# Own token rows moved to the front of each block, in a hybrid attention block on eight cores

### What does this kernel compute?

```python
h = rms_norm(x, ln_pre_mix)
z = h @ w_in + b_in
(c_q, c_kv, k_r, fq, fk, fv, f_logit, ga_logit, gb_logit) = split(z)
# mixer A: low-rank q and kv, rotary part of 32 shared by the heads, d = 64 + 32
q_mla = [q_nope, rope(q_rot)];  k_mla = [k_nope, rope(k_r)]
o_mla = causal_attention(q_mla, k_mla, v_mla, 96 ** -0.5)
# mixer B: the logit gets the cumulative log of a forget gate, F_t - F_s
F = cumsum(log_sigmoid(f_logit))
o_fox = causal_attention(fq, fk, fv, 64 ** -0.5, F)
merged = sigmoid(ga_logit) * (o_mla @ w_o_mla) + sigmoid(gb_logit) * (o_fox @ w_o_fox)
x = x + rms_norm(merged @ w_out, ln_post_mix)
h2 = rms_norm(x, ln_pre_mlp)
x = x + rms_norm(square(relu(h2 @ w_ff1)) @ w_ff2, ln_post_mlp)
```

### What was edited?

The host permutes the rows of each block of 128 tokens so that the core's own 32 come first; mask, positions and the triangle of the cumulative sum (`triP`, now loaded) are permuted with them. The own stages are gone from the sequence: GpSimd copies the first 32 columns of each transposed tile into `hTo`, and the query and gate steps read that. In the merged list the query and gate steps of a block alternate one for one with the steps of the next chunk; the last block's stand at the end. Values are stored and loaded by head pairs, and attention goes pair by pair, a piece of 2048 keys for both heads in turn. Weight casts wait for the TensorE instruction listed last before them (`pace`). The end of the merged work moves from 0.97 to 0.92, 0.95 and 0.97 of the attention block (`PH_END`). Rotary tables are made one block ahead. Several rings are shortened to make room: xn 3 to 2, kst 6 to 5, cq and sgst 2 to 1; `rtmp` shares the memory of `qtmp`.

```diff
+PH_END = (0, 0.92, 0.95, 0.97)
...
-    Vf = dscr("Vf", [8, 128, 64 * 65], BF16).ap()
-    Vm = dscr("Vm", [8, 128, 64 * 65], BF16).ap()
+    Vf = dscr("Vf", [4, 128, 64 * 130], BF16).ap()
+    Vm = dscr("Vm", [4, 128, 64 * 130], BF16).ap()
...
-        NQ = 3
+        NVV = 2
+        NQ = 4
         KT = sbX("KT", [96, NKV, 2048], BF16)
-        VV = sbX("VV", [128, NKV, 1040], BF16)
+        VV = sbX("VV", [128, NVV, 2080], BF16)
...
-        pieces = [(j, u, q) for j in range(4) for u in range(16) for q in range(j + 1)]
+        pieces = [(j, pr, q, a) for j in range(4) for pr in range(8) for q in range(j + 1) for a in range(2)]
...
+        def q_slot(j, pr, a):
+            return (2 * (j * 8 + pr) + a) % NQ
...
+            if a == 0:
+                vs = (k // 2) % NVV
+                Vs, tV = (Vm, t_Vm) if mixer == 0 else (Vf, t_Vf)
+                P.dma("sp", lambda e: e.dma_start(out=VV[:, vs, :], in_=Vs[pr % 4, :, q * 2080:(q + 1) * 2080]), [tV[q]], [v_toks[vs]])
...
         def pv():
-            j, u, grp, pt_, pttok, first, last = infl.pop(0)
-            mixer, h = units[u]
-            if first:
-                o_ring[0] += 1
-                cur_o[0] = o_ring[0] % 2
-            ok = cur_o[0]
-            otok = oa_toks[ok]
+            j, pr, q, a, grp, pt_, pttok, first, last = infl.pop(0)
+            mixer, h = pr // 4, 2 * (pr % 4) + a
+            u = mixer * 8 + h
+            otok = oa_toks[a]
+            pn = piece_no[(j, pr, q, a)]
+            vs = (pn // 2) % NVV
...
+                    vo = ((kb % 16) * 2 + a) * 65
+                    P.op("pe", lambda e: e.matmul(OA[a][0:65, c0:c0 + N], lhsT=VV[:, vs, vo:vo + 65], rhs=PT[:, pt_, off:off + N],
                                                   start=st_, stop=sp_), [pttok, v_toks[vs]], [otok], n=N)
...
+            for pr in range(8):
+                for q in range(j + 1):
+                    groups = piece_groups(j, q)
+                    for a in range(2):
+                        for gi, grp in enumerate(groups):
+                            cols = sum(b[2] for bank in grp for b in bank)
+
+                            def step(pr=pr, q=q, a=a, grp=grp, first=(q == 0 and gi == 0), last=(q == j and gi == len(groups) - 1)):
+                                qk_exp(j, pr, q, a, grp, first, last)
+                                if len(infl) > LAG:
+                                    pv()
+                            out.append((2 * cols / 2.4, step))
...
-        xn = sbY("xn", [128, 3, D], BF16)
-        xn_ring = Ring(3)
+        xn = sbY("xn", [128, 2, D], BF16)
+        xn_ring = Ring(2)
...
-        seq = []
-        for k in range(4):
-            seq += [4 * k, 4 * k + 1, 4 * k + 2, 4 * k + 3, 16 + k]
+        hTo = sbY("hTo", [128, 8, 512], BF16)
+        t_hTo = Tok()
...
+        def own_cols(c, t):
+            fst = c % 4 == 0 and t == 0
+            P.op("pool", lambda e: e.tensor_copy(out=hTo[:, :, (c % 4) * 128 + t * 32:(c % 4) * 128 + (t + 1) * 32], in_=hT[:, c % 2, :, t * 128:t * 128 + 32]),
+                 [hT_toks[c % 2][t]], ([t_hTo] if fst else []), ([] if fst else [t_hTo]), n=256)
+
+        def pace():
+            tk = Tok()
+            for i in reversed(P.ins):
+                if i.eng == "pe":
+                    tk.writers.append(i)
+                    break
+            return [tk]
...
-        pref = [lambda: wload(wcq[:].rearrange("p a b -> p (a b)"), w_cq_h.ap(), t_wcq)]
-        pref += [lambda m=m: wload(wfq[:, m].rearrange("p a b -> p (a b)"), w_fq_h.ap()[m], t_wfq[m]) for m in range(4)]
...
+        cq = sbY("cq", [128, 1, 256], F32)
         NEG = 1
-        cq_ring = Ring(2)
+        cq_ring = Ring(1)
...
-        sgst = sbY("sgst", [128, 2, 1024], BF16)
-        sgst_ring = Ring(2)
+        sgst = sbY("sgst", [128, 1, 1024], BF16)
+        sgst_ring = Ring(1)
...
-        def q_slots(p):
-            k = seq[p] - 16
-            hs = p % 2
+        def q_steps(k):
...
-                    P.op("pe", lambda e: e.matmul(yp, lhsT=wfq[:, m, fc, :], rhs=hT[:, hs, fc, :], start=(fc == 0), stop=(fc == 7)), hTr + [t_wfq[m]], [ytk])
+                    P.op("pe", lambda e: e.matmul(yp, lhsT=wfq[:, m, fc, :], rhs=hTo[:, fc, :], start=(fc == 0), stop=(fc == 7)), [t_hTo, t_wfq[m]], [ytk])
...
-            s1, s2, s3 = [[(G_, lambda g=g: gate(g)) for g in range(*r)] for r in ((0, 5), (5, 10), (10, 16))]
-            return [s0, s1, s2, s3]
+            return s0, [(G_, lambda g=g: gate(g)) for g in range(16)]
...
-        def rope_rest(k):
-            if k < 3:
-                rope_pool(csb[:, 16 * k + 16:16 * k + 32, :], t_csb[k + 1], 16 * k + 16)
-            elif k == 3:
-                rope_pool(cso[:], t_cso, 64)
-            else:
-                P.op("act", lambda e: e.activation(out=csb[:, 16:64, :], in_=csb[:, 16:64, :], func=AF.Sin), t_csb[1:4], t_csb[1:4], n=1536)
-                P.op("act", lambda e: e.activation(out=cso[:], in_=cso[:], func=AF.Sin), [t_cso], [t_cso], n=512)
+        def rope_next(k):
+            rope_pool(csb[:, k % 2], t_csb[k % 2], 16 * k)
+            P.op("act", lambda e: e.activation(out=csb[:, k % 2], in_=csb[:, k % 2], func=AF.Sin), [t_csb[k % 2]], [t_csb[k % 2]], n=512)
+
+        def rope_own():
+            rope_pool(cso[:], t_cso, 64)
+            P.op("act", lambda e: e.activation(out=cso[:], in_=cso[:], func=AF.Sin), [t_cso], [t_cso], n=512)
...
+        qst = [q_steps(k) for k in range(4)]
+
         def y_steps(p):
-            slots = chunk_slots(p) if seq[p] < 16 else q_slots(p)
+            slots = chunk_slots(p)
+            k, r = p // 4, p % 4
             out = []
             for t in range(4):
-                if p + 1 < 20:
+                if p + 1 < 16:
                     out.append((0.0, lambda t=t: sA_normA(p + 1, t)))
                 out += slots[t]
-                if p + 1 < 20:
+                if p + 1 < 16:
                     out.append((0.5, lambda t=t: sA_normB(p + 1, t)))
-                if p + 2 < 20:
+                if p + 2 < 16:
                     out.append((0.0, lambda t=t: sA_load(p + 2, t)))
-                if p == 1:
-                    out.append((0.0, lambda t=t: rope_rest(t)))
-                if p == 2 and t == 0:
-                    out.append((0.0, lambda: rope_rest(4)))
                 if p < 6:
                     out.append((0.0, lambda: emit_pref(pref, 1 if p < 2 else 2)))
-                elif p >= 10:
+                elif p >= 8:
                     out.append((0.0, lambda: emit_pref(pref2, 1)))
+            if p == 1:
+                out.append((0.0, rope_own))
+            if r == 2 and k < 3:
+                out.append((0.0, lambda: rope_next(k + 1)))
             return out
 
         yl = []
         marks = []
-        for p in range(20):
-            st_ = y_steps(p)
-            if seq[p] >= 16:
-                n0 = next(i for i, s_ in enumerate(st_) if s_[0] == 1.75 and i > 16)
-                marks.append(len(yl) + n0)
-            yl += st_
+        for p in range(16):
+            own = [(0.0, lambda t=t, p=p: own_cols(p, t)) for t in range(4)]
+            if p % 4 or p == 0:
+                yl += y_steps(p) + own
+                continue
+            qs_, gs_ = qst[p // 4 - 1]
+            last = qs_[-1]
+            for x in [x for pair in itertools.zip_longest(qs_ + gs_, y_steps(p)) for x in pair if x is not None]:
+                yl.append(x)
+                if x is last:
+                    marks.append(len(yl))
+            yl += own
+        qs_, gs_ = qst[3]
+        yl += qs_ + gs_
         for _, st_ in yl[:marks[0]]:
...
-            merge(x_steps(k - 1), yl[marks[k - 1]:(marks[k] if k < 3 else len(yl))], after_y=open_next)
+            merge(x_steps(k - 1), yl[marks[k - 1]:(marks[k] if k < 3 else len(yl))], end=PH_END[k], after_y=open_next)
...
+def _perm(g):
+    own = 32 * g + np.arange(32)
+    return np.concatenate([own, np.setdiff1d(np.arange(128), own)])
...
+        pm = _perm(g)
+        m["xb"] = np.ascontiguousarray(x[b].reshape(64, 128, D)[:, pm].reshape(S, D))

```

More of the change, by code:

```diff
@@ L1 @@
 import contextlib
+import itertools
 import types
@@ L360, in build_program @@
     poso_h = din("poso", [128, 16], I32)
-    sel_h = din("selT", [128, 32], BF16)
+    tri_h = din("triP", [128, 128])
     mask_h = din("maskT", [128, 64], BF16)
@@ L513, in build_program @@
         NKV = 3
-        NQ = 3
+        NVV = 2
+        NQ = 4
         KT = sbX("KT", [96, NKV, 2048], BF16)
-        VV = sbX("VV", [128, NKV, 1040], BF16)
+        VV = sbX("VV", [128, NVV, 2080], BF16)
         QQ = sbX("QQ", [96, NQ, 512], BF16)
         k_toks = [Tok() for _ in range(NKV)]
-        v_toks = [Tok() for _ in range(NKV)]
+        v_toks = [Tok() for _ in range(NVV)]
         q_toks = [Tok() for _ in range(NQ)]
@@ L528, in build_program, with piece_groups @@
         osb_ring = Ring(2)
[L530 to L536, removed]
+        def piece_groups(j, q):
+            if q < j:
```

(108 more changed lines are left out.)

50 lines of the change are left out of this document (19 added, 31 removed).

### What did one profiled run look like?

The page is one execution under the profiler, slowest core; times in us unless marked ns, Lnnn a source line. Parts: engine busy times, 40 slices in busy tenths (PEclk is TensorE's granted clock), DMA queues, the critical chain, the costliest instruction groups (busy, mean ns, idle before and its releaser), DMA issues.

```text
span 2354.9 us, 39541 instructions; the slowest of 8 cores (2320.0 to 2354.9 us)
## 1 busy us (share of the span) xinstructions
PE 2093.5 (89%) x11755; PEld 1045.4 (44%) x11938; DVE 712.7 (30%) x1349; ACT 1504.5 (64%) x2245; POOL 312.8 (13%) x361
## 2 busy tenths in 40 slices
PE   4676999799999799999999899999994479999997
PEld 2343555355555355555443344444441234444443
DVE  4454465324444124433310111323231401101111
ACT  3455877498777798887799789889893221313131
POOL 4500000000000000000001001111110321213121
PEclk9689999899999999999999899999997789999999
DMA  9898589549895457753339846767443251120101
GB/s 189 175 119 177 152 159 200 125 115 200 152 195 131 120 125 178 147 115 100 96 94 192 200 136 160 193 180 204 138 138 100 95 188 54 37 72 25 66 19 54
DMA packets 186467, 312.75 MB, mean 133 GB/s; under 512 B 34171, under 2 KB 108694, under 8 KB 183574
## 3 DMA queue, kind: packets, MB, share of 16 engines
q1 hardware_dynamic: 177462, 280.37, 48.7%
q0 software_dynamic: 8800, 29.84, 7.9%
HBM read 261.39 MB, written 86.97 MB: 148 GB/s over the span
## 4 chain that ended last, share of the span: by engine, by line
PE 74%; DMA 11%; ACT 6%; issue 4%; DVE 2%; POOL 1%; SPq 1%; DVEq 0%; POOLq 0%; ACTq 0%
PE sp L595 17%; PE oa L624 16%; PE pd L1402 9%; PE pd L1419 9%; PE yb L1078 4%; ACT PT L606 4%; PE yb L884 4%; PE yb L876 3%; DMA xt<-xb 3%; DMA QTm<-qmst 2%; PE yb L1298 2%; PE yb L1316 2%; PE yb L509 1%; PE yb L895 1%; DMA VV<-Vf 1%
## 5 line engine op out<-in xcount | busy, mean ns | idle before, releaser
L606 ACT ACTIVATE PT<-sp 128x1024 bf16<-128x1024 f32 (+1 forms) x1088 | 1030.4, 985 | 195.9 <-PE sp L595 94.0
L595 PE MATMUL sp<-QQ,KT 96*128 96x512 bf16 (+18 forms) x2560 | 649.1, 340 | 29.3 <-ACT PT L606 19.6
L624 PE MATMUL oa<-PT,VV 128*65 128x512 bf16 (+14 forms) x2560 | 636.0, 341 | 7.5 <-DMA VV<-Vm 5.4
L624 PEld LDWEIGHTS oa<-PT,VV 128*65 128x65 bf16 x2560 | 250.4, 112 | 211.0 <-issue 15.5
L595 PEld LDWEIGHTS sp<-QQ,KT 96*128 96x128 bf16 (+1 forms) x2560 | 205.4, 98 | 292.7 <-issue 190.5
L1402 PE MATMUL pd<-h2T,wff 128*128 128x512 bf16 x1003 | 222.6, 382 | 18.9 <-DMA wff<-FF2b 17.8
L1419 PE MATMUL pd<-wff,aT 128*128 128x512 bf16 x1004 | 220.6, 379 | 1.1
L1405 ACT ACTIVATE rl<-pd 128x512 bf16<-128x512 f32 x128 | 76.4, 597 | 165.1 <-PE pd L1402 137.8
L1078 PE MATMUL yb<-hT,wG 128*128 128x512 bf16 x484 | 132.3, 399 | 39.1 <-DVE eg L1082 17.3
L1402 PEld LDWEIGHTS pd<-h2T,wff 128*128 128x128 bf16 x1024 | 100.7, 98 | 140.1 <-issue 20.8
L1419 PEld LDWEIGHTS pd<-wff,aT 128*128 128x128 bf16 x1024 | 100.2, 98 | 120.8
(11 more groups left out here) (296 smaller groups left out, 2060.9 us busy)
## 6 DMA issues: line engine op xcount, KB each, us to landing
xt<-xb SPq DMA_DIRECT2D x64, 512.0 KB
VV<-Vm SPq DMA_DIRECT2D x80, 260.0 KB
VV<-Vf SPq DMA_DIRECT2D x80, 260.0 KB
KT<-KTm SPq DMA_DIRECT2D x80, 256.0 KB
KT<-KTf SPq DMA_DIRECT2D x80, 256.0 KB
KT<-KR SPq DMA_DIRECT2D x80, 128.0 KB
Vf<-vst SPq DMA_DIRECT2D x16, 520.0 KB
Vm<-vmst SPq DMA_DIRECT2D x16, 520.0 KB
```

The costliest lines, as they stand in the source:

```text
L595: P.op("pe", lambda e: e.matmul(SP[sp][:, bi * 512 + off:bi * 512 + off + N], lhsT=KT[0:dk, ks, (kb % 16) * 128:(kb % 16 + 1) * 128], rhs= ...
L606: P.op("act", lambda e: e.activation(out=PT[:, pt_, 0:tot], in_=SP[sp][:, 0:tot], func=AF.Exp, scale=scale), st[0:len(grp)], [pttok], n=tot)
L624: P.op("pe", lambda e: e.matmul(OA[ok][0:65, c0:c0 + N], lhsT=VV[:, vs, (kb % 16) * 65:(kb % 16 + 1) * 65], rhs=PT[:, pt_, off:off + N], s ...
```

### How long did it take before?

| | |
|---|---|
| time, median of 3 | 2357.73 us |
| profiled execution | 2356.74 us |
| its span (core 0, the slowest; the others 2320.0 to 2347.3) | 2354.9 us |
| TensorE busy | 2093.5 us (89%) |
| ScalarE busy | 1504.5 us (64%) |
| VectorE busy | 712.7 us (30%) |
| GpSimd busy | 312.8 us (13%) |
| DMA: bytes, packets | 312.75 MB, 186467 |
| mean granted TensorE clock, core 0 | 0.955 |
| chain that ended last | PE 74%, DMA 11%, ACT 6%, issue 4%, DVE 2% |

### What was expected?

The prediction took the kernel to be bound by TensorE, busy 2093.5 of 2354.9 us. From 2357.7 us it took off 34 for the holes and 11.5 for the transposes, giving 2312 us, range 2268 to 2352.

### What happened to the run time?

The kernel now needs 2.5% less time.

The changed kernel takes 2297 us where the kernel before takes 2351 to 2362 (four runs): the ratio is 0.9747, 95% interval 0.9708 to 0.9786, so 2.5% faster. (Of its four runs, two at 2390 and 2441 us were disturbed on one half of the chip and are left out; the others took 2298.05 and 2296.40 us.) The profiled execution took 2298.05 us. The mean span of the eight cores falls by 47.5 us, from 2335.4 to 2287.9 us, that of the slowest by 58.4.

What follows compares the result with a forecast made beforehand.

Steps and rivals of the forecast that it cites:

- the holes at the hand-overs: Where each query block is finished, TensorE idles 51.6 us in all; mixing and earlier end recover two thirds, 34 us.
- the own tiles are worth their transposes: Dropping 16 of 80 normalised tiles saves 128 transposes, 11.5 us of TensorE; norms and 8 MB of loads count nothing.
- the wider rows of the values: Values stored by head pairs double the row length of loads that are mostly hidden: nothing counted.
- its case for a slower kernel: Shared banks, short rings and waiting weight loads keep all holes, adding some 10 us per mixed chunk: 2376 us; slower, chance 0.10.
- The sum, 46 us: Whole kernel: the forecast saving, 34 us from the holes and 11.5 us from the dropped transposes, giving 2312 us.
- the frame: Whole kernel: TensorE bound, 2093.5 of 2354.9 us, nearly full in merged work; time is to be won where it idles.

### Why the prediction had the time but not the cause

The main cause of the gain is that DMA transfers hold up the chain of waits less, and not that other work covers the holes. On core 0 their share of the chain that ended last falls from 11% to 6% when the weight casts (transfers of GpSimd that turn float32 weights into bfloat16) are made to wait for TensorE, to 4% with the values stored by head pairs as well, and to 3% with the whole change; TensorE's idle time falls from 261.4 to 210.2 us.

Three parts of the change give the 2.5%, each undone by itself in the changed kernel and added in turn to the kernel before. Waiting casts: undone they cost 1.77% (42 us), put alone into the kernel before they gain 1.05% (25 us). Values by head pairs: undone they cost 1.65% (39 us), added to the waiting casts they gain 0.6% (14 us). Leaving out the second load, norm and transposes of the core's own rows (the own tiles): put back they cost 1.35% (32 us), and their removal, as the last step from the kernel before, gains 1.3% (30 us, with some small edits). Added step by step, 25, 14 and 30 us, with a loss of some 9 us for the mixing that lies within the measurement, they make up the 2.5%. Undone one at a time they come to 113 us, twice the gain, so they are not independent. That they relieve the same transfers would explain it; no run undid two at once to show it. For the first two parts the traces show which transfers stood in the way; for the third they show the time and where it is lost, and how much of that is its loads stays open.

**The prediction: mixing the query steps with the next chunk, and ending the merged work earlier, fills the holes at the hand-overs, 34 us.** This step failed. The holes on core 0 (TensorE's idle time where a block's queries are handed to its attention) went from 51.6 to 29.5 us, 22 us instead of 34, and mostly not by these two edits. With the query steps put back in a block of their own the holes are 34.0 us, and the kernel is no slower (0.9707 of the time before, against 0.9747 with mixing). With only the waiting casts and the values by pairs added to the kernel before, so with neither edit, they are 33.0 us.

The chain had been read rightly: the store of the queries stood on it at each hand-over, for 10.29, 12.15 and 13.57 us. But these were taken as the store's own length, to be covered with other work, and most of that was waiting beside other transfers. At the second and third hand-over these were weight casts: five and six of 256 KB go out around the two stores. With the casts made to wait, and nothing else changed, the store on the chain at the third takes 3.00 us. With the casts freed again in the changed kernel, six of 256 KB go out from 400 to 440 us, the store there takes 8.66 us and the hole is 18.2 us (41.78 busy of 60), though the query steps are mixed. At the first hand-over there are no casts from 160 to 240 us; the DMA engines were busy 0.77 of the time from 180 to 240 us with other loads and stores. In the changed kernel the one store left on the chain is there, and takes 4.08 us. With the casts freed again it takes 2.68 us, so there it was not they that had held it up; which of the other edits shortened it was not separated. The Trainium skill's page "DMA: Bandwidth & Descriptors" says, under "Issuing engines are not separate DMA queues", that transfers started by different engines run on the same 16 DMA engines and interleave. This trace is in keeping with it, by the 12.15, 13.57 and 8.66 us beside GpSimd's casts and the 3.00 without.

**The prediction: the own tiles are worth their transposes, 11.5 us of TensorE time; their loads and norms lie off the path.** The term was mis-sized: 30 to 32 us. The transposes alone were priced about right: with the own tiles put back, TensorE is busy 10.1 us longer up to the last value projection on core 0, but that time is 31.6 us longer, and in the other 21.5 TensorE idles. The term counted TensorE's busy time, and the stretch ahead of the first attention is not bound by TensorE: it was busy 153.3 of 239.8 us there before the change. How much of the idle time is loads and how much the chain of norm, transpose and copy was not tried.

**The prediction: the wider rows of the values double what is mostly hidden, nothing.** Wrong by 14 to 39 us. It was the loads of attention that were looked at, and they are indeed hidden: with the rows short again TensorE waited 0.9 us for them on core 0. The stores were not: in the first stage one staging tile per mixer is refilled by each chunk, and with rows of 520 bytes again TensorE stood 9.5 and 5.1 us behind a copy that waited for its store. The same 862 matmuls took 231.7 us for 209.0, of which 14.5 us more idle and 8.2 us more busy time, at a mean granted clock of 0.84 for 0.89. That is the larger part of the 32.5 us by which core 0 grew; 10.9 us came later, and their cause is open.

**The prediction had no term for the waiting casts; it named them only in its case for a slower kernel, as waits added to each mixed chunk.** There the sign was wrong. They were read as waits added, not as waits taken from everything that shares the transfers. They give 19.8 us between the first attention and the last value projection and 11.4 us in the last attention stage, for the same number of matmuls.

So the time was right by luck. The sum, 46 us, came near the measured 58 to 60 by errors of both signs: a cause that gave nothing was priced at 34 us, and three others that gave the whole were priced at 11.5 us together. What was right is the frame: TensorE's busy time hardly changed (2093.5 to 2072.2 us on core 0, part of it a higher mean granted clock in the first stage, 0.84 to 0.89), and most of the gain is its idle time.

### What carries over to other kernels?

When a short store or load stands on the chain with 10 to 40 us, look at what other queues issue in the same stretch before planning work to cover it: the profile's list of DMA issues by window showed the bursts of casts that the chain of waits names nowhere. A prefetch without a dependency goes out when its queue comes free, and here that was twice just when the queries were handed over; one wait on the last TensorE instruction spread the casts and was worth 25 us alone. And a saving is priced at the stage where it acts: the own tiles were 10 to 11.5 us of TensorE's busy time, and 30 us of the kernel's, much of it ahead of the first attention, where TensorE was not the limit.

### What did the runs show of the hardware that was not expected?

Before the change one of two neighbouring cores (0 and 1, 2 and 3, and so on) was longer than the other. In the profiled execution it was the even one each time, by 17.5 to 19.5 us (2354.9 and 2335.4, 2347.3 and 2328.7, 2338.7 and 2320.6, 2337.5 and 2320.0). In other executions of the same kernel it was the odd one in some of the pairs (2349.1 and 2359.1, 2326.5 and 2343.5), so it is not the core's number. With the casts paced alone the pairs still differed by 13 to 18 us in the profiled execution; with the values by pairs as well, by at most 9.5 us, and after the whole change by at most 11. So part of the gain of the slowest core, 58 us where the mean of all cores gained 47.5, is that the cores of a pair came closer. Why two cores with the same program differ was not tried.
